# First modulation of an encoder layer: eight row blocks of 2048 columns in place of four column blocks, and three of four weight remainders moved to GpSimd

**Profiler page.** How to read it: one execution, slowest core, us unless ns; L and a number is a source line. 1 busy time by engine, 2 the same in 40 slices (tenths; PEclk the granted TensorE clock), 3 DMA queues, 4 the chain that set the end, 5 groups by cost and what they waited for, 6 DMA issues and landing times.

```text
span 775.8 us, 9948 instructions
## 1 busy us (share of the span) xinstructions
PE 709.9 (92%) x3694; PEld 564.7 (73%) x3694; DVE 518.1 (67%) x655; ACT 401.4 (52%) x488; POOL 172.3 (22%) x107
## 2 busy tenths in 40 slices
PE   3889999999999999999999899999999999999800
PEld 3567677777888788888888577888888888888600
DVE  2635653802545445887128799999999999999537
ACT  4432225223645636323225278777777777777323
POOL 0003233333223132359640100000011000000040
PEclk9999999999999999999998799999999999999965
DMA  9992677758415522575803599999999999994163
GB/s 314 298 284 75 183 235 241 244 161 233 123 28 207 146 82 70 202 221 201 325 0 123 187 419 378 374 405 389 393 410 393 395 405 388 388 392 168 74 230 122
DMA packets 79615, 192.22 MB, mean 248 GB/s; under 512 B 14350, under 2 KB 55574, under 8 KB 73436
## 3 DMA queue, kind: packets, MB, share of 16 engines
q1 hardware_dynamic: 72196, 169.86, 62.1%
q0 software_dynamic: 4272, 11.31, 4.0%
q10 hardware_dynamic: 3112, 10.59, 3.4%
HBM read 179.10 MB, written 16.83 MB: 253 GB/s over the span
## 4 chain that ended last, share of the span: by engine, by line
PE 67%; DVE 11%; issue 10%; ACT 5%; SPq 4%; DMA 2%; POOLq 0%; POOL 0%; DVEq 0%; ACTq 0%
PE psum L819 53%; PE psum L903 2%; ACT xbuf L1443 2%; SPq L671 2%; ACT xbuf L1451 2%; PE psum L1224 2%; PE psum L936 2%; SPq L638 2%; PE psum L1077 1%; DVE moe_low L2241 1%; PE psum L889 1%; DVE xbuf L1874 1%; DVE stat L1879 1%; DMA slot<-ada_w 1%; PE psum L1100 1%
## 5 line engine op out<-in xcount | busy, mean ns | idle before, releaser
L2354 POOL TENSOR_TENSOR low_ring<-front_ring,high_ring 128x1024 fp32r<-128x1024 f32 x49 | 119.4, 2440 | 262.1 <-ACT high_ring L1348 262.1
L1348 ACT ACTIVATE high_ring<-front_ring 128x1024 fp32r<-128x1024 f32 x51 | 53.9, 1056 | 172.7 <-PE psum L819 121.0
L2241 DVE TENSOR_TENSOR moe_low<-front_ring,half_high 128x2048 fp32r<-128x2048 f32 x48 | 109.3, 2290 | 12.5 <-ACT half_high L1532 12.2
L819 PE MATMUL psum<-h_low,high_ring 128*128 128x512 f32 x288 | 107.2, 390 | 0.0
L819 PE MATMUL psum<-half_high,xsT_low 128*128 128x512 f32 x256 | 102.1, 399 | 2.7 <-DVE moe_low L2241 1.4
L819 PE MATMUL psum<-half_high,xsT_high 128*128 128x512 f32 x256 | 100.3, 392 | 0.0
L819 PE MATMUL psum<-moe_low,xsT_high 128*128 128x512 f32 x256 | 100.2, 391 | 0.0
L1532 ACT ACTIVATE half_high<-front_ring 128x2048 fp32r<-128x2048 f32 x48 | 91.7, 1916 | 12.0 <-PE psum L819 9.8
L819 PE MATMUL psum<-h_high,low_ring 128*128 128x512 f32 x224 | 91.2, 407 | 1.2 <-DVE low_ring L1742 1.2
L819 PE MATMUL psum<-h_high,high_ring 128*128 128x512 f32 x224 | 87.4, 390 | 0.0
L2241 DVE TENSOR_TENSOR moe_low<-slots,half_high 128x2048 fp32r<-128x2048 f32 x32 | 73.1, 2287 | 1.0 <-ACT half_high L1532 0.9
(11 more groups left out here) (314 smaller groups left out, 1277.4 us busy)
## 6 DMA issues: line engine op xcount, KB each, us to landing
front_ring<-w_down SPq DMA_DIRECT2D x16, 2048.0 KB, 10.6
front_ring<-w_in SPq DMA_DIRECT2D x34, 512.0 KB, 6.1
xbuf<-ada_w SPq DMA_DIRECT2D x32, 512.0 KB, 4.4
slot<-w_gate SPq DMA_DIRECT2D x8, 2048.0 KB, 10.4
front_ring<-w_up SPq DMA_DIRECT2D x8, 2048.0 KB, 10.4
slots<-w_up SPq DMA_DIRECT2D x8, 2048.0 KB, 10.8
slots<-w_gate SPq DMA_DIRECT2D x8, 2048.0 KB, 10.2
y_rows<-inout ACTq DMA_DIRECT2D x16, 512.0 KB, 10.6
```

Source lines behind the costliest of these rows:

```text
L819: mm = pe.matmul(out, lhs(a, k), rhs(b, k), start=(start and k == 0 and a == 1), stop=(stop and k == count - 1 and (a, b) == (0, 0)))
L1348: act.activation(dst, src.rearrange("p (k n) -> p k n", k=KD), ACT.Copy).then_inc(high_ready, 1)
L2241: dve.tensor_tensor(low_of(slot, h), half_of(slot, h), half_high[place].bitcast(F32), ALU.subtract).then_inc(low_dve, 1)
L2354: pool.tensor_tensor(low, src, high.bitcast(F32), ALU.subtract).then_inc(low_ready, 1)
```

**Starting point.**

| what | value |
|---|---|
| time, median of 3 runs | 775.98 us (774.87 to 776.4) |
| span of the profiled execution, the time that its profile gives | 775.8 us |
| TensorE matmul busy | 709.9 us (92%) |
| VectorE, ScalarE, GpSimd busy | 518.1, 401.4, 172.3 us |
| mean granted TensorE clock | 0.962 of full speed |
| TensorE busy in each window of 10 us from 0 to 60 us | 1.35, 6.96, 7.37, 8.17, 7.89, 10.00 us |
| TensorE busy from 60 to 160 us, the windows read | all of it |
| remainders of a piece on GpSimd (L2354), 128x1024 | 49 of 2440 ns each |
| remainders of a first piece on VectorE (L1742), 128x1024 | 1.22 to 1.23 us each |

**Computes.**

```python
mod = jax.nn.silu(c) @ ada_w + ada_b                    # ada_w is 1024 x 6144
sh1, sc1, g1, sh2, sc2, g2 = jnp.split(mod[:, None, :], 6, axis=-1)
h = rms_norm(x, norm1_g) * (1 + sc1) + sh1              # needs columns 0 to 2047 of mod
proj = h @ w_in                                         # attention, mLSTM and gate projections
...
x = x + g1 * (merged @ w_out)
h2 = rms_norm(x, norm2_g) * (1 + sc2) + sh2
x = x + g2 * hier_moe(h2, ...)
```

**Patch.** The first 2048 columns of ada_w are read as eight blocks of 128 whole rows of 2048 columns, one transfer each, all ahead of the four pieces. first_row multiplies one row block for all 2048 columns and adds it in one bank; after the eighth there is one copy, one group of four transposes, one addition and one scale for all k. The products of the four pieces come after that; keep_clock (products of the identity whose results are not used) stands between the later rows and around the transposes. The remainder of the keys stays on VectorE, the other three are made on GpSimd.

```diff
-        first_blocks = [slots45[:, 0, :], slots45[:, 1, :], rot_pT[:, 0:4096], slot3[:, :]]
+        first_places = [slots45[:, 0, :], slots45[:, 1, :], rot_pT[:, 0:4096], slot3[:, :]]
+        first_rows = [place[:, i * 2 * D:(i + 1) * 2 * D] for place in first_places for i in range(2)]
...
-            if piece in FIRST_PIECES:
-                eng.wait_ge(first_low, n)
+            if n == 1:
+                eng.wait_ge(first_low, 1)
+            elif piece in FIRST_PIECES:
+                eng.wait_ge(later_low, n - 1)
             else:
                 eng.wait_ge(low_ready, n - len(FIRST_PIECES))
...
-            def load_first(n):
-
-                wide = first_blocks[n].rearrange("p (k i c) -> p k i c", k=KD, i=2)
-                for i in range(2):
-                    a = i * D + n * 2 * P
-                    sp.dma_start(wide[:, :, i, :], ada_w[0, :, a:a + 2 * P].rearrange("(k p) c -> p k c", p=P)
-                                 ).then_inc(first_landed[n], 16)
+            def load_first(j):
+
+                sp.dma_start(first_rows[j], ada_w[0, j * P:(j + 1) * P, 0:2 * D]).then_inc(first_landed[j], 16)
...
-            load_first(0)
-            load_piece(("ak", 0))
-            load_first(1)
-            load_piece(("av", 0))
-            load_piece(("aq", 0))
-            load_first(2)
-            load_piece(("aq", 1))
-            load_first(3)
+            for j in range(KD):
+                load_first(j)
+            for piece in FIRST_PIECES:
+                load_piece(piece)
...
+            def first_row(j):
+
+                if j == 0:
+                    wait_bank(pe, "first")
+                pe.wait_ge(first_landed[j], 16)
+                for g in range(4):
+                    mm = pe.matmul(bank("first")[g * QUAD:(g + 1) * QUAD, :], cT[:, j, :],
+                                   first_rows[j][:, g * COLS:(g + 1) * COLS], start=(j == 0), stop=(j == KD - 1))
+                if j == KD - 1:
+                    mm.then_inc(psum_full, 1)
+
+            def turn_first():
+
+                wait_emptied(pe, "first")
+                transposes("column", [modrow[:, :, :].rearrange("p a b -> p (a b)")[:, c * P:(c + 1) * P]
+                                      for c in range(4)])
...
-            turn_tokens(0)
-            turn_tokens(1)
-            first_block(0)
-            turn_tokens(2)
-            turn_tokens(3)
-            turn_block(0)
-            for k in range(4, KD):
+            for k in range(4):
                 turn_tokens(k)
+            for j in range(KD):
+                first_row(j)
+                if j < 2:
+                    turn_tokens(4 + 2 * j)
+                    turn_tokens(5 + 2 * j)
+                elif j < KD - 1:
+                    keep_clock(4, psum[:, 7, 0:P], ident)
+            wait_emptied(pe, f"xT{KD - 1}")
+            keep_clock(4, psum[:, 5, 0:P], ident)
+            turn_first()
+            keep_clock(12, psum[:, 5, 0:P], ident)
             to_keys, to_values, to_query0, to_query1 = FIRST_PIECES
-            first_block(1)
-            columns_out(to_keys, range(0, 1))
-            turn_block(1)
-            columns_out(to_keys, range(1, 2))
-            columns_out(to_values, range(0, 2))
-            columns_out(to_keys, range(2, 4))
-            columns_out(to_values, range(2, 4))
-            first_block(2)
-            columns_out(to_query0, range(0, 1))
-            turn_block(2)
-            columns_out(to_query0, range(1, 2))
-            first_block(3)
-            columns_out(to_query0, range(2, 4))
-            turn_block(3)
-            columns_out(to_keys, range(4, 6))
-            columns_out(to_values, range(4, 6))
-            columns_out(to_query0, range(4, 6))
-            columns_out(to_query1, range(0, 6))
-            for piece in FIRST_PIECES:
-                columns_out(piece, range(6, KD))
+            columns_out(to_keys, range(0, 2))
+            for k in range(2, KD):
+                columns_out(to_keys, range(k, k + 1))
+                columns_out(to_values, range(0, 2) if k == 2 else range(k - 1, k))
+            columns_out(to_values, range(KD - 1, KD))
+            columns_out(to_query0)
+            columns_out(to_query1)
...
-                act.wait_ge(scale1_ready, k // 2 + 1)
+                act.wait_ge(scale1_ready, 1)
...
-            empty_tokens(0)
-            empty_tokens(2)
+            for k in range(0, KD, 2):
+                empty_tokens(k)
             split_high(0)
-            empty_tokens(4)
-            for n in range(4):
-                make_h(2 * n)
-                make_h(2 * n + 1)
-                if n == 0:
-                    empty_tokens(6)
-                if n < 3:
-                    split_high(n + 1)
+            make_h(0)
+            make_h(1)
+            split_high(1)
+            for k in range(2, 5):
+                make_h(k)
+            split_high(2)
+            for k in range(5, KD):
+                make_h(k)
+            split_high(3)
...
+            def empty_first():
+                wait_full(dve, "first")
+                emptied(dve.tensor_copy(modrow[:, :, :].rearrange("p a b -> p (a b)"), bank("first")))
+
+            def first_turned():
+
+
+                wait_full(dve, "column")
+                turned_rows = bank("column").rearrange("p (c g w) -> p g c w", c=4, g=4)[:, :, :, 0:REQS]
+                start = gainT[:, 32:48].rearrange("p (g c r) -> p g c r", g=4, r=1).to_broadcast([P, 4, 4, REQS])
+                emptied(dve.tensor_tensor(modT[:, 0:4], turned_rows, start, ALU.add))
+                wait_emptied(dve, "column")
+                gain = gainT[:, 0:KD].rearrange("p (k r) -> p k r", r=1).to_broadcast([P, KD, REQS])
+                dve.scalar_tensor_tensor(out=scale1[:, :, :], in0=modT[:, 2:4].rearrange("p g c r -> p (g c) r"),
+                                         scalar=1.0, in1=gain, op0=ALU.add, op1=ALU.mult).then_inc(scale1_ready, 1)
...
-            def low_first(n):
-
-                piece = FIRST_PIECES[n]
-                dve.wait_ge(high_ready, n + 1)
+            def low_first():
+
+                piece = FIRST_PIECES[0]
+                dve.wait_ge(high_ready, 1)
...
-            empty_tokens(1)
-            empty_block(0)
-            empty_tokens(3)
-            low_first(0)
-            block_turned(0)
-            empty_tokens(5)
-            for n in range(FIRST_BLOCKS):
-                split_h(2 * n)
-                split_h(2 * n + 1)
-                if n == 0:
-                    empty_tokens(7)
-                elif n < 3:
-                    low_first(n + 1)
-                if n + 1 < FIRST_BLOCKS:
-                    empty_block(n + 1)
-                    block_turned(n + 1)
-                    if n == 0:
-                        low_first(1)
+            for k in range(1, KD, 2):
+                empty_tokens(k)
+            empty_first()
+            first_turned()
+            low_first()
+            for k in range(KD):
+                split_h(k)
...
-            def low_part(piece):
+            def low_part(piece, done=low_ready):
                 n = SPLITS.index(piece)
                 pool.wait_ge(high_ready, n + 1)
                 src = raw_piece(piece).rearrange("p (k n) -> p k n", k=KD)
                 high, low = split_piece(piece, KD)
-                pool.tensor_tensor(low, src, high.bitcast(F32), ALU.subtract).then_inc(low_ready, 1)
-
+                pool.tensor_tensor(low, src, high.bitcast(F32), ALU.subtract).then_inc(done, 1)
+
+            for piece in FIRST_PIECES[1:]:
+                low_part(piece, later_low)
```

More of the change, by code:

```diff
@@ L111 @@
 RAW_PIECES = [p for p in PIECES if p not in ADA_PIECES]
-FIRST_BLOCKS = KD // 2
 def slot_of(piece):
@@ L177, in list_groups @@
     turned = lambda *ks: [(f"xT{k}", "sv"[k % 2]) for k in ks]
[L178 to L181, removed]
+    g = [("cT", "s"), ("gainT", "v")] + turned(*range(KD)) + [("first", "v"), ("column", "v")]
     for piece in FIRST_PIECES:
@@ L217 @@
 BANK.update({f"xT{k}": n for k, n in enumerate((0, 1, 2, 3, 4, 5, 4, 5))})
-BANK.update({f"first{n}": 6 for n in range(FIRST_BLOCKS)})
-BANK.update({f"column{n}": 7 for n in range(FIRST_BLOCKS)})
+BANK.update({"first": 6, "column": 7})
 PROJECTED = [name for name, _ in GROUPS[INDEX["raw2"] + 1:INDEX["score0.0"]]]
@@ L429, in hybrid_layer @@
         landed = [sem(f"landed{i}") for i in range(RAW_SLOTS)]
-        first_landed = [sem(f"first_landed{i}") for i in range(4)]
+        first_landed = [sem(f"first_landed{j}") for j in range(KD)]
         ada_landed = [sem(f"ada_landed{i}") for i in range(ADA_SLOTS)]
@@ L435, in hybrid_layer @@
         first_low = sem("first_low")
+        later_low = sem("later_low")
         h_ready = sem("h_ready")
@@ L1682, in empty_ada @@
                 wait_full(dve, name)
-                if s in (2, 3):
-                    wait_full(dve, f"column{s}")
+                if s == 2:
+                    wait_full(dve, "column")
                 if s == 2:
```

**Effect.** Change in run time: +0.98%.

The changed kernel takes 782.91 us (median of 4 runs, 782.32 to 784.07) against 775.9 us for the kernel before in the same job: ratio 1.0098, 95% interval 1.0082 to 1.0113. It is 7.0 us slower; the forecast was 774.0.

A forecast was written before the change was run, and what follows sets the result against it. Transfers, then TensorE, set the pace: last row 29.5 us, scale 32.7, first product 35.0, plus 22.3 of products and 1.8 of stalls, end 59.1, 2.0 earlier than before; hence 774.0 us, range 771.9 to 776.6.

The forecast's parts named there:

- Rows ahead, at full rate: Row reads ahead of the pieces: 8 KB rows at 400 GB/s, remaining 8.1 MB in 20.3 us, last row in at 29.5.
- The step from the last row to the scale: After the last row lands: its product (0.85), copy, four transposes and two additions take about 3.2 us; scale at 32.7.
- Fillers hold the clock: On TensorE: the fillers were assumed to hold the clock; before, a pause left the fourth block at 3.34 us against 1.93.
- 1.8 us of stalls for the products: First pieces' products: 1.8 us added to 22.3, for h pairs 1.1 us apart and values awaiting GpSimd's remainder (2.44 against 1.22).
- The shift reaches the end nearly whole: After the first pieces' products: later windows show TensorE full, so a shift of their 61.16 us end reaches the kernel's end.
- The rest of the sum: From scale to products' end: scale 32.7, first product 35.0, 96 products 22.3 us, end 59.1, 2.0 us earlier.
- The strongest way to slower: Row reads at only 345 GB/s, arriving 3.1 us later: products end at 62.2, kernel 777.1 us; slower overall had chance 0.12.

**Why the prediction was wrong.**

The main cause: two additions of the change held up the path that the row reads had shortened. The fillers (products of the identity, meant to keep the clock) between the row products delayed the first product of the pieces by 3.3 us (38.82 against 35.49 us), and the remainders on GpSimd stopped VectorE, which stretched the products by 3.7 us (27.9 against 24.2). The products of the first pieces therefore ended 5.6 us later than before the change (66.74 against 61.16 us) in place of about 2 us earlier. A side effect of the numbering of the accumulator banks added 1.0 us further on. That is 6.6 of the 7.0 us by which the kernel became slower; the rest is not explained.

- **Rows ahead, at full rate: right.** It was estimated that 8 KB rows move at 400 GB/s and that the last is in at 29.5 us. They moved at 407 to 435 until 26 us, and the last landed at 30.1. That the landing came so close is in part luck: the higher rate was offset by 372 and 311 GB/s in the last slices.
- **The step from the last row to the scale: wrong, and the first half of the loss.** It was assumed that TensorE is free when the last row lands, so that the scale stands at 32.7 us; fillers were thought of only as what holds the clock. They stood in line with the row products on TensorE: each row product started only when the fillers ahead of it had ended. Transposes of x kept TensorE from the third row product until 22.98 us. Rows 3 to 7 were no longer waited for: with the fillers left out TensorE ran these products back to back from 23.1 us on. With them a row took 2.09 us in place of 0.87, and TensorE reached the eighth row, which landed at 30.1, 3.3 us late. The scale stood at 36.4. With fillers only behind the seventh product, where TensorE had to wait anyway, and with the other two causes removed, the scale stood at 33.0 and the first product started at 35.49 us in place of 38.82 (with the remainders alone moved back to VectorE it still started at 38.66).
- **Fillers hold the clock: right, and they were needed.** In the changed kernel the granted clock read 1.00 in every window from 13 to 60 us. Without any between the rows TensorE paused for 2.71 us, the granted clock fell to 0.50, and the products of the first pieces ended 1.9 us earlier in place of the 3.3 expected (780.44 us, ratio 1.0058). With nine fillers in that pause alone the granted clock read 1.00 throughout 30 to 34 us.
- **1.8 us of stalls for the products: mis-sized, and the second half of the loss.** The 96 products need 22.3 us; in the changed kernel they took 27.9 from the first to the end, so the stalls were 5.6 us. The longer remainder on GpSimd (2.4 us against 1.22) was counted only as a delay of the values. What it did was to stop VectorE: casts of 0.42 us took 1.81 and 2.63, a subtraction of 0.69 took 2.75, each until just after the remainder on GpSimd had ended, and h came late for the keys. With the three remainders back on VectorE and nothing else changed, every cast took 0.42 us again, the products took 24.2 us (stalls of 1.9), and the kernel took 778.54 us (ratio 1.0038 to the kernel before, against 1.0098 for the whole change). The Trainium skill says in SBUF — State Buffer, section "Who interferes with whom", that a VectorE operation in a two-port mode contends with GpSimd, as does one with two SBUF inputs when the GpSimd operation reads SBUF, and of the ports that they share: "Whoever issues first gets the shared pair for the whole instruction". The trace agrees on who waits: a cast that began 0.08 us ahead of a remainder took 0.42 us, the subtraction that began 0.38 us behind the same remainder's start took 2.75, and a remainder that began just behind the start of a subtraction took 2.91 us in place of 2.46. In which mode the casts ran is not shown.
- **The shift reaches the end nearly whole: wrong by 1.0 us.** It rested on windows that had been read up to 160 us. The products ended 5.58 us later than before, but the first maximum over the scores 6.55 later (198.66 against 192.11 us). A group's bank is its running number modulo eight; six groups fewer in the numbering gave the scores banks that VectorE and then ScalarE had still to empty. With the numbering moved back alone the two pauses of the scores (0.64 and 0.35 us) were gone.
- **The rest of the sum held.** With the three causes removed and fillers only in the pause, the products of the first pieces ended at 59.68 us, where 59.1 had been forecast, and the kernel took 773.52 us against 775.49 for the kernel before, ratio 0.9976 (0.9964 to 0.9989). From the start of the eighth row product to the scale it took 3.0 us (3.2 forecast), and from there to the first product 2.5 (2.3 forecast). The first maximum over the scores came 1.5 us earlier than in the kernel before (190.62 against 192.11 us), which lies inside the interval of the gain in time.
- **The strongest way to slower named the wrong thing.** It was slow rows, 777.1 us; the rows were fast, and what TensorE and VectorE did once they had come was not looked at.

**What to carry to other kernels.**

A filler that keeps the clock costs its full time wherever the engine is behind its data: walk the queue with arrival times and place fillers only where the engine would wait, and no longer than that wait. Before an operation moves from VectorE to GpSimd, look at what VectorE does in those microseconds: the price is not the longer operation but the casts and two-input operations that stand still beside it. When groups are added or taken away, print which bank each later group got and who still has to empty it.

**What the runs showed of the hardware that was not expected.**

- Transfers of the same 1 MiB came at a rate that went with the size of their contiguous pieces: about 345 GB/s in 1 KB pieces, 407 to 435 in 8 KB rows; x in 4 KB rows came at 411 to 419.
- A pause of 2.7 to 2.9 us of TensorE was soon followed by a granted clock of 0.50 to 0.61, read in windows of 2 us; with nine fillers in that pause, which left 0.55 us idle, it read 1.00. A pause of 2.27 us for h was followed by 0.50 (42 to 44 us) in the kernel without fillers between the rows, and by 1.00 in the changed kernel, so the length of the pause alone does not tell.
- A VectorE operation that waits for GpSimd shows as a long operation and not as idle time. In the changed kernel the waits counted against TensorE point to VectorE; only the length of the casts beside the times of GpSimd shows who is behind it.
